# Upward feed-forward blocks as 512-column matmuls, with the halves added and downward low parts made on VectorE

### What does this kernel compute?

```python
D_MODEL = 1024; SEQ = 256; DEPTH = 2; D_FF = 2816
def _swiglu(x, w1, w3, w2):
    return (jax.nn.silu(x @ w1) * (x @ w3)) @ w2
def first_block(...):
    for l in range(DEPTH):
        x = _layer_norm(a * x + 0.5 * _swiglu(x, ffn1_w1[l], ffn1_w3[l], ffn1_w2[l]), ln1_g[l], ln1_b[l])
        ...                       # token mixing, cross attention
        x = _layer_norm(a * x + 0.5 * _swiglu(x, ffn2_w1[l], ffn2_w3[l], ffn2_w2[l]), ln4_g[l], ln4_b[l])
def half_ffn(x, g, w1, w3, w2):
    return x + FFN_RES * swiglu(rmsnorm(x, g), w1, w3, w2)
def second_block(...):
    for layer in range(DEPTH):
        x = half_ffn(x, ...)      # then a mixer
        x = half_ffn(x, ...)      # then a gated projection of p
```

### Which lines change?

In the "first" stage and the four "rms" stages the high and the low part of x lie in one buffer `XP`. Each tile of an upward block gives two matmuls: `wl` with the high part (256 columns), and `wh` with both parts (512 columns), which leaves the product with the low part of x in the second half of the bank. ScalarE copies that half to SBUF and VectorE adds it to the first half, once for each upward block, before the gate and the product are made. The low part of each downward block of these stages is made by VectorE (`weight_low`, one subtraction 128x1024) and no more by GpSimd, after the hidden tile of the group; the two engines count them on semaphores of their own. SyncE's and GpSimd's loops are unrolled for it. The three "ln" stages and all that lies between the stages keep their matmuls.

```diff
@@ -81,15 +81,44 @@
...
+def low_by_vector():
+
+    def ffn(by):
+        return [False, False] + [False, False, by] * (FC - 1) + [by]
+
+    out = []
+    for l in range(DEPTH):
+        out += ffn(l == 0)
+        out += [False] * (count_first() - 6 * FC)
+        out += ffn(False)
+    for l in range(DEPTH):
+        out += ffn(True)
+        out += [False] * MIX_BLOCKS[l]
+        out += ffn(True)
+        out += [False] * (DC + 2)
+    return out
...
@@ -217,15 +249,15 @@
-        XHB = sb("XHB", [P, DC, T + 2], F32R)
-        XLB = sb("XLB", [P, DC, T + 2], F32R)
+        XP = sb("XP", [P, 2, DC, T + 2], F32R)
+        XHB, XLB = XP[:, 0, :, :], XP[:, 1, :, :]
...
@@ -351,14 +385,8 @@
-            trips = (NB - RAW) // RAW
-            with sp.Fori(0, trips) as it:
-                for j in range(RAW):
-
-                    sp.wait_ge(lo_done, it * RAW + (j + 1))
-                    sp.dma_start(raw[:, j, :], stream[it * RAW + (RAW + j)]).then_inc(raw_landed[j], 16)
-            for n in range(RAW + trips * RAW, NB):
-                sp.wait_ge(lo_done, n - RAW + 1)
+            for n in range(RAW, NB):
+                sp.wait_ge(lo_of(BY_VECTOR[n - RAW]), LOWS[n - RAW])
                 sp.dma_start(raw[:, n % RAW, :], stream[n]).then_inc(raw_landed[n % RAW], 16)
...
@@ -370,19 +398,14 @@
-            def low(j, first):
-                r, s = j % RAW, j % SPLIT
-                pool.wait_ge(hi_done, first + 1)
+            for n in range(NB):
+                if BY_VECTOR[n]:
+                    continue
+                r, s = n % RAW, n % SPLIT
+                pool.wait_ge(hi_done, 2 * n + 1)
                 pool.tensor_tensor(wl[:, s, 0:512], raw[:, r, 0:512], wh[:, s, 0:512].bitcast(F32), ALU.subtract)
-                pool.wait_ge(hi_done, first + 2)
-                pool.tensor_tensor(wl[:, s, 512:], raw[:, r, 512:], wh[:, s, 512:].bitcast(F32), ALU.subtract).then_inc(lo_done, 1)
-
-            trips = NB // BODY
-            with pool.Fori(0, trips) as it:
-                for j in range(BODY):
-                    low(j, it * (2 * BODY) + 2 * j)
-            for n in range(trips * BODY, NB):
-                low(n, 2 * n)
+                pool.wait_ge(hi_done, 2 * n + 2)
+                pool.tensor_tensor(wl[:, s, 512:], raw[:, r, 512:], wh[:, s, 512:].bitcast(F32), ALU.subtract).then_inc(lo_pool, 1)
...
@@ -400,10 +423,49 @@
                 t.up(("round", b))
                 return R[:, b, :]
 
-            def weights():
+            def weights(by=False):
                 n = t.n["block"]
-                pe.wait_ge(lo_done, t.up("block"))
+                t.up("block")
+                pe.wait_ge(lo_of(by), t.up(("lows", by)))
+                assert t.it is not None or (BY_VECTOR[n] == by and LOWS[n] == t.n[("lows", by)])
                 return n % SPLIT
+
+            def product(o, w, both, start, stop, begins=False, end=None):
+
+                i = pe.matmul(o[:, 0:T], wl[w], both[:, 0, :], start=start, stop=False, skip_group_check=True)
+                if begins:
+                    i.then_inc(block_begun, 1)
+                i = pe.matmul(o.rearrange("p (a t) -> p a t", a=2), wh[w], both, start=False, stop=stop, skip_group_check=True)
+                if end is not None:
+                    i.then_inc(end, 1)
+
+            def dense_halves():
+
+                s, o = weights(), claim()
+                for k in range(DC):
+                    product(o, (slice(None), s, slice(k * P, k * P + P)), XP[:, :, k, 0:T], k == 0, k == DC - 1,
+                            begins=k == 0, end=chunk_ready if k == DC - 1 else None)
+
+            def together_halves(n, ready, lead=0):
+
+                slots, outs = [], []
+
+                def part(j, k):
+                    w = (slice(None), slots[j], slice(k * P, k * P + P))
+                    product(outs[j], w, XP[:, :, k, 0:T], k == 0, k == DC - 1, begins=k == (0 if j == 0 else DC - 1),
+                            end=chunk_ready if k == DC - 1 else None)
+
+                for j in range(n):
+                    slots.append(weights())
+                    outs.append(claim())
+                    for k in range(lead):
+                        if j == 0:
+                            ready(k)
+                        part(j, k)
+                for k in range(lead, DC):
+                    ready(k)
+                    for j in range(n):
+                        part(j, k)
 
             def three(o, w, hi, lo, start, stop, begins=False, end=None):
...
@@ -529,9 +591,14 @@
                 if kind == "ln":
                     means(mean)
 
+                by = kind != "ln"
+
                 def up_pair():
-                    dense(hi, lo, width=width)
-                    dense(hi, lo, width=width)
+                    for _ in range(2):
+                        if by:
+                            dense_halves()
+                        else:
+                            dense(hi, lo, width=width)
 
                 def down(f, end=None, opens=False):
...
@@ -540,13 +607,16 @@
-                    s = weights()
+                    s = weights(by)
                     for c in range(DC):
                         three(Y[:, c // 2, (c % 2) * T:(c % 2) * T + T], (slice(None), s, slice(c * P, c * P + P)),
                               HH[:, f % 2, :], HL[:, f % 2, :], False, False, begins=c == 0,
                               end=end if c % 2 == 1 else None)
 
-                together(2, hi, lo, split_ready, width, lead)
+                if by:
+                    together_halves(2, split_ready, lead)
+                else:
+                    together(2, hi, lo, split_ready, width, lead)
                 trips = (FC - 2) // 4
                 if kind != "first":
...
@@ -1256,18 +1327,22 @@
             def ffn(kind, late=None, eps=None):
                 def gate(j):
                     e, a = EB[:, j % 2, :], M[:, 2 + j % 2, :]
-                    if kind == "first":
+                    if kind == "ln":
+                        skip(2)
+                    else:
                         m, o = chunk()
-                        a = o[:, 0:T]
-                        skip(1)
-                    else:
-                        from_dve()
-                        skip(2)
+                        give_dve(act.activation(M[:, 4 + j % 2, :], o[:, T:2 * T], ACT.Copy))
+                        if kind == "first":
+                            a = o[:, 0:T]
+                    from_dve()
                     if kind == "ln":
                         step(act.activation(a, a, ACT.Identity, bias=BB[:, j % 2, 0:1]))
                     give_dve(act.activation(e, a, ACT.Tanh, scale=0.5))
 
                 def rounded(j):
+                    if kind != "ln":
+                        m, o = chunk()
+                        give_dve(act.activation(M[:, 6 + j % 2, :], o[:, T:2 * T], ACT.Copy))
                     from_dve()
                     give_dve(act.activation(HH[:, j % 2, :], HID[:, j % 2, :], ACT.Copy))
...
@@ -1897,12 +1972,26 @@
+            def weight_low(n):
+
+                dve.wait_ge(hi_done, t.up("hi", 2 * (n - t.n["at"])))
+                t.up("at", n - t.n["at"])
+                r, s = n % RAW, n % SPLIT
+                dve.tensor_tensor(wl[:, s, :], raw[:, r, :], wh[:, s, :].bitcast(F32), ALU.subtract).then_inc(lo_vector, 1)
+
+            def halves_added(o, c):
+
+                from_act()
+                return tt_(o[:, 0:T], o[:, 0:T], M[:, c, :], ALU.add)
+
             def hidden_first(j):
                 e, h = EB[:, j % 2, :], HID[:, j % 2, :]
+                m, o = chunk()
+                give_act(halves_added(o, 4 + j % 2))
                 from_act()
-                m, o = chunk()
                 take(stt(e, e, 1.0, o[:, 0:T], ALU.add, ALU.mult), m)
                 m, o = chunk()
+                step(halves_added(o, 6 + j % 2))
                 take(stt(h, e, 0.25, o[:, 0:T], ALU.mult, ALU.mult), m)
                 dve.sem_inc(dve_act, 1)
...
@@ -1911,12 +2000,14 @@
             def hidden_rms(j, opens=False):
                 e, h, a, v = EB[:, j % 2, :], HID[:, j % 2, :], M[:, 2 + j % 2, :], HID[:, 2 + j % 2, :]
                 m, o = chunk()
+                step(halves_added(o, 4 + j % 2))
                 give_act(tt_(a, o[:, 0:T], S3[:, 0:T], ALU.mult))
                 if opens:
                     step(stt(S4[:, 0:T], S3[:, 0:T], 0.25, S3[:, 0:T], ALU.mult, ALU.mult))
                 from_act()
                 take(stt(e, e, 1.0, o[:, 0:T], ALU.add, ALU.mult), m)
                 m, o = chunk()
+                step(halves_added(o, 6 + j % 2))
                 take(tt_(v, o[:, 0:T], S4[:, 0:T], ALU.mult), m)
...
@@ -1957,13 +2050,16 @@
                         if 2 <= j < 2 + DC:
                             scaled(j - 2)
                 else:
-                    per = {"chunk": 8, dve_pe: 4, act_dve: 8, dve_act: 4 if kind == "first" else 8,
+                    weight_low(at + 4)
```

(42 more changed lines are left out.)

### What did one profiled run look like?

The page is one execution under the profiler, slowest core; times in us unless marked ns, Lnnn a source line. Parts: engine busy times, 40 slices in busy tenths (PEclk is TensorE's granted clock), DMA queues, the critical chain, the costliest instruction groups (busy, mean ns, idle before and its releaser), DMA issues. The chain is left out here.

```text
span 2776.7 us, 60567 instructions
## 1 busy us (share of the span) xinstructions
PE 2654.9 (96%) x21312; PEld 2578.5 (93%) x21312; DVE 1355.8 (49%) x2564; ACT 1491.8 (54%) x2317; POOL 2204.3 (79%) x1681
## 2 busy tenths in 40 slices
PE   8999999989999999999999989998999999999997
PEld 8998998989999989998989989988999899898996
DVE  2126535567556555635657453356433633535334
ACT  4445556565555545556555554457545544665444
POOL 8886776858979967776859969977999699767994
PEclk9999999999999999999999999999999999999998
DMA  6554444534545544443535535544555355444552
GB/s 242 184 185 139 149 155 137 175 114 160 187 154 180 184 148 165 152 159 122 175 107 190 181 128 191 181 152 137 188 187 182 130 189 182 156 140 155 186 186 77
DMA packets 123537, 450.49 MB, mean 162 GB/s; under 512 B 13680, under 2 KB 13680, under 8 KB 122992
## 3 DMA queue, kind: packets, MB, share of 16 engines
q1 hardware_dynamic: 121104, 441.43, 47.8%
q10 hardware_dynamic: 2272, 6.82, 0.7%
HBM read 447.14 MB, written 1.05 MB: 161 GB/s over the span
## 5 line engine op out<-in xcount | busy, mean ns | idle before, releaser
L376 POOL TENSOR_TENSOR wl<-raw,wh 128x512 fp32r<-128x512 f32 x836 | 1113.9, 1332 | 552.1 <-ACT wh L1157 448.2
L410 PE MATMUL R<-XHB,wh 128*128 128x256 f32 (+1 forms) x4136 | 1176.4, 284 | 7.1 <-POOL wl L378 3.2
L414 PE MATMUL R<-XHB,wl 128*128 128x256 f32 (+1 forms) x4136 | 1169.0, 283 | 0.0
L413 PE MATMUL R<-XLB,wh 128*128 128x256 f32 (+1 forms) x4136 | 1164.8, 282 | 0.0
L378 POOL TENSOR_TENSOR wl<-raw,wh 128x512 fp32r<-128x512 f32 x836 | 1142.7, 1367 | 0.0
L1157 ACT ACTIVATE wh<-raw 128x1024 fp32r<-128x1024 f32 x765 | 801.5, 1058 | 234.3 <-PE R L410 148.2
L410 PEld LDWEIGHTS R<-XHB,wh 128*128 128x128 f32 x4136 | 781.5, 189 | 13.3 <-issue 4.4
L413 PEld LDWEIGHTS R<-XLB,wh 128*128 128x128 f32 x4136 | 784.5, 190 | 2.0 <-issue 1.2
L414 PEld LDWEIGHTS R<-XHB,wl 128*128 128x128 f32 x4136 | 783.2, 189 | 0.0
L410 PE MATMUL Y<-BH,wh 128*128 128x256 f32 x1408 | 397.9, 283 | 1.7 <-DVE BL L1898 1.4
L414 PE MATMUL Y<-BH,wl 128*128 128x256 f32 x1408 | 396.5, 282 | 0.0
(11 more groups left out here) (412 smaller groups left out, 3268.0 us busy)
## 6 DMA issues: line engine op xcount, KB each, us to landing
raw<-in_stream SPq DMA_DIRECT2D x836, 512.0 KB, 3.3
G<-in_wcmp ACTq DMA_DIRECT2D x2, 1024.0 KB, 5.5
G<-in_mem ACTq DMA_DIRECT2D x2, 1024.0 KB, 7.2
TB<-in_table SPq DMA_DIRECT2D x1, 1312.0 KB, 12.6
X<-in_x SPq DMA_DIRECT2D x2, 512.0 KB, 5.5
out_dram<-X ACTq DMA_DIRECT2D x4, 256.0 KB, 2.2
WS<-in_mix_w ACTq DMA_DIRECT2D x2, 256.0 KB, 5.4
PTS<-in_mix_b ACTq DMA_DIRECT2D x2, 256.0 KB, 5.5
```

The lines of the kernel that those rows point to most:

```text
L376: pool.tensor_tensor(wl[:, s, 0:512], raw[:, r, 0:512], wh[:, s, 0:512].bitcast(F32), ALU.subtract)
L410: i = pe.matmul(o, wh[w], hi, start=start, stop=False, skip_group_check=True)
L413: pe.matmul(o, wh[w], lo, start=False, stop=False, skip_group_check=True)
L414: i = pe.matmul(o, wl[w], hi, start=False, stop=stop, skip_group_check=True)
```

### What were the times without the change?

| | before |
|---|---|
| median of 3 runs | 2779.09 us (2779.05 to 2779.68) |
| span of the profiled execution | 2776.7 us |
| PE busy | 2654.9 us (96%), 21312 matmuls |
| DVE busy | 1355.8 us (49%) |
| ACT busy | 1491.8 us (54%) |
| POOL busy | 2204.3 us (79%) |
| weight blocks | 836 of 512 KB |
| TensorE clock granted | 0.9 or more of full speed in 39 of the 40 slices, 0.8 in the last |

### Did it help?

Run time went up by 1.2%.

The change makes the kernel slower: 2811.60 us median of 4 runs (2809.28 to 2813.78) against 2779.07 us before, a ratio of 1.0123 with a 95% interval of 1.0111 to 1.0136 (the two medians alone give 1.0117). That is 32.5 us more, where 13 us more had been forecast with a range that ended at 2805 us.

What follows compares the result with a forecast made beforehand. TensorE was taken as the bound inside the five stages, with GpSimd and VectorE having room. A loss of 18 to 28 us at the stage ends less a gain of 8 was stated as about 13 us more: 2792 us, range 2773 to 2805.

Steps and rivals of the forecast that it cites:

- One 512-column matmul in the place of two of 256 gives back about 8 us: Inside the five stages: a pair of 237 ns becomes 232, 1760 tiles times 4.4 ns, about 8 us gained.
- GpSimd's relief: Inside the five stages: taking work off GpSimd gives nothing, since it wasn't the bound.
- 3 to 4 us at each start of an rms stage: First downward block of four rms stages: copies, additions and a weight subtraction lengthen the chain, 12 to 16 us in all.
- the two copies and two additions: First downward block of an rms stage: operations of 0.42 us each join the chain, 1.8 us with hand-overs.
- The weight subtraction: First downward block of an rms stage: low part of the weight block, 2.3 us, perhaps 1.3 where GpSimd leaves it alone.
- 1 to 2.5 us at each last group: Last downward block of five stages: copy and addition, 0.9 us, plus two weight subtractions; 5 to 12 us in all.
- The two weight subtractions ahead of the last tile: End of each stage: they lie before the last hidden tile on VectorE, within the 1 to 2.5 us a stage.
- the sum: Whole kernel: loss 18 to 28 us at the stage ends, gain 8 inside; about 13 us more, 2792 us.
- The rival: Inside the stages: 11.6 ns saved on each of 1760 tiles, 20 us; ends cost 12; 2771 us; faster had chance 0.25.

### Why was the prediction partly right and wrong in size?

**The main cause.** The change lengthens the chain by which VectorE and ScalarE make the first and the last hidden tile of a stage, where TensorE has nothing else to do. TensorE waits 35.2 us there in place of 7.7 us, and its clock falls to the half level in and behind these waits (granted 0.50 from 1665 to 1671 us, behind the first wait of one stage). With the first and the last group of each stage put back to the old form the kernel took 2764.1 us, against 2811.6 us with the whole change and 2779.1 us before: the ends hold the whole loss, and the middle gains. The waits alone are 27.5 us of it. With TensorE kept busy in the waits by matmuls of zeros, and all else the same, the kernel took 2801.3 us, so the clock is about 10 us: 10.3 us by the medians, 9.4 us with each kernel against the kernel before of its own round, 12.6 us by the same matmuls in the two traces. Inside the stages about 9 us are gained. 27.5 + 10.3 - 9 is 29 us of the 32.5 measured; the first downward block of the first stage came 1.1 us later (27.97 against 26.86 us), and 2 to 3 us are left unassigned, less than runs of one kernel differ here.

**"One 512-column matmul in the place of two of 256 gives back about 8 us": right.** It was sized from 232 ns for a 512-column and 118 ns for a 256-column matmul elsewhere in the kernel. Between the first downward and the last upward matmul of the first stage lay 171.07 us before and 169.46 us after, with 320 tiles between: 5.0 ns a tile, or 9 us for 1760. With the low parts alone on VectorE the pace inside was that of before (506 matmuls in 60 us), so GpSimd's relief gave nothing, as forecast.

**"3 to 4 us at each start of an rms stage": the place right, the size too small.** In the stage at 1660 us TensorE waited 3.94 and 0.65 us where it had waited 0.21 us, 4.4 us more; the four starts together wait 18.5 us where they had waited under 1 us, and 12 to 16 us had been forecast. Of the terms, the durations of the two copies and two additions were right (1.6 us, and 1.8 us with hand-overs as forecast). The weight subtraction was put at 2.3 us from another line; it took 1.22 us here. Two terms were missing. ScalarE rounds a weight block (1.06 us) between the tanh and the copy of the second half, so the copy stands behind it; before, VectorE read the bank itself and didn't wait for ScalarE's queue there. The copy of the first half stands behind such a rounding as well, and VectorE sat idle 1.30 us for it. And the delay pushed VectorE's product of two SBUF tiles onto GpSimd's subtraction: 1.51 us in place of 0.42. With the copy of the second half alone put ahead of the rounding at the ends of the stages the product took 0.42 us again, the waits fell from 35.2 to 24.3 us, and the kernel took 2794.7 us, 16.9 us less than with the change as it was (14.9 us with each against the kernel before of its own round). How that splits between the rounding and the product was not measured.

**"1 to 2.5 us at each last group": near, by the wrong cause.** The wait in that stage grew from 0.71 to 2.59 us, the four rms stages' last waits are 2.6 to 3.0 us, and over the five stages the growth is 10.9 us, inside the forecast 5 to 12. That is luck in part. The two weight subtractions ahead of the last tile, which were to cost a good part, ended at 1836.39 us, before the copy that VectorE needed (1836.09 to 1836.47 us). What held the chain was ScalarE's queue: a table load of 1.28 us and a rounding of 1.06 us ahead of the copy of the second half. The product beside GpSimd took 1.53 us, but at this place it had taken 1.51 us before the change too; only in the two rms stages where it had taken 0.4 us, and TensorE had waited less than 0.1 us, is it part of the growth, and there the waits are now 3.04 and 2.96 us.

**The step that failed: the sum held waits and no clock.** It priced an idle TensorE at the idle time. Its waits came to 18 to 28 us and its gain to 8 us, and the measured 27.5 and 9 us lie at the upper end of that; what no term held is the clock, about 10 us. The kernel took 19.5 us more than the forecast: about 10 us are the clock, and most of the rest is the waits, 27.5 us where the sum had put some 21. (The forecast's own terms give 10 to 20 us more, 15 in the middle, not the 13 that it states, and would end at 2799 us.) The downward matmuls behind the longer wait started 0.21 us apart in place of 0.12, and the granted clock was 0.69 in the 11 us from the start's wait on, against 1.00 with the waits filled. The time at the half level, from the mean granted clock, was 94 us before and 124 us after. About 26 us less of it (0.983 in place of 0.978 to 0.979 in the timed runs, 95 against 121 us) went with 10.3 us less time, 0.4 us for each. The Trainium skill, TensorE: Matmul & The Clock Gate, section Terms, puts the penalty at the throttled time times the missing share of the clock, which is 0.5 here. The 0.4 is near that, and the runs scatter too much to tell the two apart.

**The rival, that the wide matmul pays a fixed 11.6 ns once in place of twice and the kernel ends at 2771 us: wrong.** A tile saved 5.0 ns, not 11.6.

**Parts.** The 512-column matmuls with their copies and additions alone gave 2807.1 us, and the low parts on VectorE alone 2785.0 us, 28.9 and 6.7 us over the kernel before; together 35.6, against 32.5 measured. The starts hold more of the loss than the ends: with the first group of each stage alone put back it was 2783.5 us, 26 to 28 us less than with the whole change.

### What carries over to other kernels?

Where a pipeline has a first and a last step at which the next engine has no other work, cost every operation added to that chain there in full, and leave those steps in their old form while the middle changes; here that turned a ratio of 1.0123 into 0.995. List what stands in each engine's queue between two links of the chain, not the links alone: one copy put ahead of one rounding was worth 15 to 17 us, with the slower product that its delay had caused. A wait of TensorE can cost more than itself: at the starts here it idled 4.3 to 5.1 us, and the matmuls behind ran at the half clock each time.

### What was not expected of the hardware?

- In these traces VectorE and GpSimd don't share time when both read two SBUF tiles; the later one stands still. The product that takes 0.42 us started at 1663.28 us, 0.04 us behind a GpSimd subtraction that ran to 1664.50 us, and ended at 1664.79 us. In the kernel before it began at 1659.15 us and took 0.42 us, and there GpSimd's subtraction, begun at 1659.16 us, took 1.55 us in place of 1.27. In the kernel with the copy moved, the weight subtraction took 2.17 us in place of 1.23. The Trainium skill, SBUF — State Buffer, section Who interferes with whom, says that the two engines share one port pair by an exclusive lock; the trace agrees.
- Matmuls of zeros kept the granted clock at 1.00 through waits of 4 to 5 us (0.69 without them), and the matmul behind the wait started 0.12 us later, at 1667.26 in place of 1667.14 us.
- The clock didn't fall behind every wait: of the last waits of the four rms stages, 2.59, 3.04, 2.60 and 2.96 us, three were followed by a last block of 3.8 to 4.4 us, and the one of 2.60 us by one of 2.83 us, as with the waits filled.
- The time at the half clock differs between runs of one kernel, by up to 28 us as worked out from the mean granted clock: with first and last groups as before, 2772.24 us at a granted clock of 0.983 and 2763.39 to 2764.49 us at 0.988. What sets it in a run was not tried.
